# Expert pairs in three chains with repeated gate and up weights left in place, and a ninth attention tile of one unit

## The edit

- The pairs' order is no longer from both ends but in three chains, one for each gate and up buffer: pairs 0 to 10, 11 to 21 and 22 to 31, one of each in turn. Where a tile has the same expert as the tile before it in its chain, its index for gate and up is put out of bounds, and the buffer keeps what it has. The down weights are fetched as before, by an index of their own.
- The ninth attention tile has one unit: four heads of 32 query rows each lie side by side in one set of 128 partitions. Small transfers put the result in order.
- The identity matrix is loaded once for all phases, and attention waits for its constants later.
- In the decode phase four of the nine input norms come after the first key products.

```diff
                 ch.done(v.memset(coef[:, 0:1], 1.0))
                 ch.link(v.tensor_tensor(coef[:, 1:2], lexp[:, 1:2], lexp[:, 0:1], ALU.subtract))
                 v.tensor_scalar(coef[:, 1:2], coef[:, 1:2], -LAM_INIT, None, ALU.add).then_inc(lam_ready, 1)
-                for k in range(5, TILES):
-                    norm(k)
...
                     if j < STEPS:
                         score(j)
+                    if 5 + j < TILES:
+                        norm(5 + j)
                     if i == CHUNKS - 3 and b < BS:
...
 GU_RING = 3
-PAIR_ORDER = [0, 1, 2] + [p for i in range((PAIRS - 3) // 2) for p in (PAIRS - 1 - i, GU_RING + i)] + [GU_RING + (PAIRS - 3) // 2] * ((PAIRS - 3) % 2)
+CHAIN_STARTS = [sum(len(range(c, PAIRS, GU_RING)) for c in range(i)) for i in range(GU_RING)]
+PAIR_ORDER = [CHAIN_STARTS[j % GU_RING] + j // GU_RING for j in range(PAIRS)]
...
 
         flat = ps[:].rearrange("p b j -> p (b j)")
-        units = [(k, A_ORDER[k], h) for k in range(TILES) for h in range(H)]
+        SHARE = P // H
+        units = [(0, A_ORDER[0], H - 1)] + [(k, A_ORDER[k], h) for k in range(1, TILES) for h in range(H)]
...
+                sp.wait_ge(ao_cleared, 1)
                 sp.wait_ge(ao_ready, 1)
+                for h in range(H):
+                    sp.dma_start(ao[0:tail, 0, h, :], ao_first[h * SHARE:h * SHARE + tail, :]).then_inc(ao_filled, 16)
                 sp.dma_start(ao[tail:tail + BS, 0, :, :].rearrange("p h j -> p (h j)"), A["mix"][LP:LP + BS, HW:2 * HW]).then_inc(ao_filled, 16)
...
             def _(dve):
                 v = nc.vector
                 ch = Chain(dve, steps, 0)
-                dve.wait_ge(loaded, 16 * 4)
                 v.tensor_copy(ident_b[:], ident[:]).then_inc(mask_ready, 1)
-                v.tensor_copy(causal_b[:], causal[:]).then_inc(mask_ready, 1)
                 for t in range(TILES):
                     dve.wait_ge(kq_ps, t + 1)
                     v.tensor_scalar(qT[:, :, t * P:(t + 1) * P], ps[:, turn_banks(t) + 1, :].rearrange("p (h j) -> p h j", h=H), DQ ** -0.5, None, ALU.mult).then_inc(qT_ready, 1)
+                dve.wait_ge(loaded, 16 * 3)
+                v.tensor_copy(causal_b[:], causal[:]).then_inc(mask_ready, 1)
 
                 def maximum(n, c):
...
+                def norm_first():
+                    dve.wait_ge(osq_ready, 1)
+                    ch.link(v.tensor_reduce(ss[:, 0:1], osq[:, 0:1, :], AX_X, ALU.add))
+                    rsqrt(nc, ch, rn[:, 0:1], ss[:, 0:1], rt[:, 0:1], 1.0 / DV, EPS, times=1.0 - LAM_INIT)
+                    v.scalar_tensor_tensor(ao_first[:], av[:, 0, :], rn[:, 0:1], w_sub[:], ALU.mult, ALU.mult).then_inc(ao_ready, 1)
+
...
-                ch.link(v.tensor_scalar(ownr[:, PAIRS:PAIRS + GU_RING], ownr[:, PAIRS:PAIRS + GU_RING], float(NE - 1), None, ALU.min))
-                ch.link(v.tensor_scalar(ownr[:], ownr[:], float(P), lane[:], ALU.mult, ALU.add))
-                v.tensor_copy(w_row[:], ownr[:]).then_inc(own_ready, 1)
+                for c in CHAIN_STARTS:
+                    ch.done(v.tensor_scalar(ownr[:, PAIRS + c:PAIRS + c + 1], ownr[:, PAIRS + c:PAIRS + c + 1], float(NE - 1), None, ALU.min))
+                ch.sync()
+                ch.done(v.tensor_tensor(again[:, 1:SLOT_TILES], ownr[:, 1:SLOT_TILES], ownr[:, 0:SLOT_TILES - 1], ALU.is_equal))
+                ch.link(v.tensor_scalar(own_row[:], ownr[:], float(P), lane[:], ALU.mult, ALU.add))
+                ch.link(v.tensor_tensor(again[:, 1:SLOT_TILES], again[:, 1:SLOT_TILES], in_chain[:, 1:SLOT_TILES], ALU.mult))
+                v.tensor_tensor(w_row[:], own_row[:], again[:], ALU.add).then_inc(own_ready, 1)
+                v.tensor_copy(d_row[:], own_row[:]).then_inc(own_ready, 1)
 
...
+                def scores_first():
+
+                    t = A_ORDER[0]
+                    wd = (t + 1) * P
+                    for k0 in range(0, wd, 512):
+                        k1 = min(k0 + 512, wd)
+                        for h in range(H):
+                            for c in range(2):
+                                pe.matmul(score_columns(c, k0, k1)[h * SHARE:(h + 1) * SHARE, :], qT[DQ * c:DQ * (c + 1), h, t * P:t * P + SHARE], KT[DQ * c:DQ * (c + 1), h, k0:k1],
+                                          start=True, stop=k1 != wd, skip_group_check=True)
+                    for c in range(2):
+                        for h in range(H):
+                            last = pe.matmul(score_columns(c, wd - P, wd)[h * SHARE:(h + 1) * SHARE, :], ident_b[:, 0:SHARE], causal_b[:], start=False, stop=True, skip_group_check=True)
+                        last.then_inc(s_ps, 1)
+
...
+                def weigh_first(i):
+
+                    t, (j0, j1) = A_ORDER[0], groups[0][i]
+                    pe.wait_ge(wT_ready, i + 1)
+                    for j in range(j0, j1):
+                        for h in range(H):
+                            last = pe.matmul(ps[h * SHARE:(h + 1) * SHARE, AV_PS, 0:DV], wT[:, i % 2, (j - j0) * P + h * SHARE:(j - j0) * P + (h + 1) * SHARE], vals[:, j, h * DV:(h + 1) * DV],
+                                             start=(j == 0), stop=(j == t))
+                    if j1 == t + 1:
+                        last.then_inc(av_ps, 1)
+
...
-                scores(0)
+                scores_first()
...
-                                                in_offset=bass.IndirectOffsetOnAxis(ap=w_row[:, tile:tile + 1], axis=0),
+                                                in_offset=bass.IndirectOffsetOnAxis(ap=d_row[:, tile:tile + 1], axis=0),
                                                 bounds_check=NE * P - 1, oob_is_err=False).then_inc(d_loaded[j % 2], 16)
...
     c["lane_p"] = r.astype(f)[:, None]
+    in_chain = np.full(SLOT_TILES, f(NE * P))
+    in_chain[[half * PAIRS + c0 for half in range(2) for c0 in CHAIN_STARTS]] = 0
+    c["in_chain"] = np.ascontiguousarray(np.broadcast_to(in_chain, (P, SLOT_TILES)))
```

More of the change, by code:

```diff
@@ L134, in units_of, with phase_project_and_decode @@
     return range(min(a, len(UNITS)), min(b, len(UNITS)))
-def phase_project_and_decode(nc, ps, A, keep):
+def phase_project_and_decode(nc, ps, A, keep, ident):
     with ExitStack() as ctx, own_semaphores(nc) as own:
@@ L550, with phase_recurrence @@
 LEVELS = [6] * LAST + [max(1, (LP - LAST * P - 1).bit_length() - 1)]
-def phase_recurrence(nc, ps, A, keep):
+def phase_recurrence(nc, ps, A, keep, ident):
     with ExitStack() as ctx, own_semaphores(nc) as own:
@@ L566, in phase_recurrence @@
         HW = H * P
-        ident, upper, ones = sb("ident", [P, P]), sb("upper", [P, P]), sb("ones", [P, P])
+        upper, ones = sb("upper", [P, P]), sb("ones", [P, P])
         levels, pairs_t = sb("levels", [P, 7, P]), sb("pairs_t", [P, P])
@@ L631, in _ @@
             def _(sp):
-                for dst, src in ((ident[:], A["ident"]), (upper[:], A["upper"]), (ones[:], A["ones"]),
+                for dst, src in ((upper[:], A["upper"]), (ones[:], A["ones"]),
                                  (levels[:], A["levels"]), (pairs_t[:], A["pairs_t"]), (rowmask[:], A["rowmask"]),
@@ L681, in _ @@
                 ch = Chain(pool, psteps, 0)
-                pool.wait_ge(c_loaded, 176)
+                pool.wait_ge(c_loaded, 160)
                 pool.wait_ge(gate_c, 1)
@@ L736, in _ @@
                 ch = Chain(act, asteps, 0)
-                act.wait_ge(c_loaded, 176)
+                act.wait_ge(c_loaded, 160)
                 act.wait_ge(gate_a, 1)
@@ L872, in _ @@
                 ch = Chain(dve, dsteps, 0)
-                dve.wait_ge(c_loaded, 176)
+                dve.wait_ge(c_loaded, 160)
                 v.tensor_tensor(gc[:], ab[:, :, 0:H], bc(dt_bias[:].rearrange("p (o h) -> p o h", o=1), P, TILES, H), ALU.add).then_inc(gate_a, 1)
@@ L1040, in _ @@
             def _(pe):
-                pe.wait_ge(c_loaded, 176)
+                pe.wait_ge(c_loaded, 160)
                 pe.wait_ge(gate_c, 1)
@@ L1172, in _, with phase_sample_gdn @@
                         merge(t, 6)
-def phase_sample_gdn(nc, ps, A, keep, arena, all_qk):
+def phase_sample_gdn(nc, ps, A, keep, ident, arena, all_qk):
     N = BS * H
@@ L1184, in sem @@
             return own("sg_" + n)
-        ident, ones = sb("ident", [P, P]), sb("ones", [P, P])
+        ones = sb("ones", [P, P])
         state = sb("state", [P, N, DV])
@@ L1210, in phase_sample_gdn @@
         s_loaded, o_ready, stored = sem("s_loaded"), sem("o_ready"), sem("stored")
-        LOADS = 8 + BS
+        LOADS = 7 + BS
         row0 = CONV_W - 1 + LP
@@ L1223, in _ @@
                                  (w_gn[:], A["w_gnorm"].partition_broadcast(N)),
-                                 (ident[:], A["ident"]), (ones[:], A["ones"])]:
+                                 (ones[:], A["ones"])]:
                     sp.dma_start(dst, src).then_inc(loaded, 16)
@@ L1355, with phase_attention_and_mix @@
 GU_RING = 3
```

(64 more changed lines are left out.)

6 lines of the change are left out of this document (removed).

## What the kernel has to compute

```python
c, z, a, b, dq, dk, dv = split_proj(rmsnorm(x, w_norm_mix) @ w_in)
g_out = gdn_branch(c, z, a, b, ...)                    # gated delta rule, 4 heads
w = softmax(q1 @ k1.T) - lam * softmax(q2 @ k2.T)      # per head, causal for the prompt, cache for decode
a_out = rmsnorm(w @ v, w_subln) * (1 - lam_init)
x = x + concat(g_out, a_out) @ w_out
h = rmsnorm(x, w_norm_ffn)                             # then top 2 of 32 experts a row, from one group of 8
for each chosen expert e: y += weight * (silu(h @ w_gate[e]) * (h @ w_up[e])) @ w_down[e]
return rmsnorm(x + y, w_final)                         # and the new states and cache rows
```

## The kernel as it stood

| what | before |
|---|---|
| median of 3 runs | 2327.03 us |
| the profiled execution's own time | 2337.24 us |
| its span in the profile | 2335.2 us |
| mean granted TensorE clock | 0.861 |
| TensorE busy | 1699.2 us (73%) |
| VectorE busy | 1360.0 us (58%) |
| moved by DMA | 577.29 MB, mean 247 GB/s |
| from HBM read | 576.15 MB |

### Its profile

How to read it: one execution, slowest core, us unless ns; L and a number is a source line. 1 busy time by engine, 2 the same in 40 slices (tenths; PEclk the granted TensorE clock), 3 DMA queues, 4 the chain that set the end, 5 groups by cost and what they waited for, 6 DMA issues and landing times. The chain is left out here.

```text
span 2335.2 us, 20926 instructions
## 1 busy us (share of the span) xinstructions
PE 1699.2 (73%) x7692; PEld 899.8 (39%) x7692; DVE 1360.0 (58%) x1919; ACT 418.9 (18%) x1070; POOL 711.6 (30%) x564
## 2 busy tenths in 40 slices
PE   4896888888887704766767165888885399998890
PEld 2442323232333204666667144445553133333330
DVE  3798889888999136777774444565754211111116
ACT  1200000000000013233332103233431011111111
POOL 1245555564565304233322000000000343333312
PEclk8997999999996656998898557899997599999995
DMA  8478999999999943132110533010100799999986
GB/s 305 166 269 329 424 424 425 424 425 425 422 426 423 368 151 113 59 117 73 64 64 14 185 97 132 23 46 24 45 23 19 313 408 422 422 422 408 414 317 261
DMA packets 122203, 577.29 MB, mean 247 GB/s; under 512 B 25727, under 2 KB 32767, under 8 KB 76254
## 3 DMA queue, kind: packets, MB, share of 16 engines
q0 software_dynamic: 63824, 448.56, 46.7%
q1 hardware_dynamic: 58022, 127.34, 15.2%
q10 hardware_dynamic: 256, 0.07, 0.0%
HBM read 576.15 MB, written 52.15 MB: 269 GB/s over the span
## 5 line engine op out<-in xcount | busy, mean ns | idle before, releaser
L514 PE MATMUL ps<-pd_w_in,pd_xT 128*128 128x512 f32 (+1 forms) x1152 | 485.8, 576 | 0.0
L430 DVE TENSOR_TENSOR pd_keys<-pd_keys,pd_q 128x2048 f32<-128x2048 f32 x128 | 292.9, 2289 | 66.7 <-DMA pd_keys<-in_cache_k,pd_pages 66.1
L514 PEld LDWEIGHTS ps<-pd_w_in,pd_xT 128*128 128x128 f32 x1152 | 220.7, 208 | 279.5 <-issue 279.5
L437 DVE TENSOR_REDUCE pd_s<-pd_keys 128x32 f32<-128x2048 f32 x128 | 291.4, 2278 | 0.0
L291 POOL DMA_INDIRECT pd_keys<-in_cache_k,pd_pages x128 | 171.1, 1337 | 309.1 <-DVE pd_s L437 286.7
L526 PE MATMUL ps<-pd_vals,pd_w 128*32 128x512 f32 x1024 | 160.2, 709 | 122.5 <-DMA pd_vals<-in_cache_v,pd_pages 93.5
L298 POOL DMA_INDIRECT pd_vals<-in_cache_v,pd_pages x128 | 208.8, 1632 | 96.9 <-PE ps L526 39.3
L1491 POOL DMA_DIRECT2D scr_hn<-am_hn x9 | 6.1, 676 | 516.6 <-DVE am_hn L1615 516.6
L2056 PE MATMUL ps<-arena,ex_xT 128*64 128x512 f32 x704 | 156.8, 598 | 0.0
L2085 PE MATMUL ps<-ex_w_d,ex_hhT 128*64 128x512 f32 x512 | 127.4, 643 | 31.1 <-issue 29.9
L343 ACT ACTIVATE pd_out<-ps 128x512 f32<-128x512 f32 (+1 forms) x72 | 38.9, 543 | 558.1 <-PE ps L514 558.1
(11 more groups left out here) (380 smaller groups left out, 2584.7 us busy)
## 6 DMA issues: line engine op xcount, KB each, us to landing
gd_cs<-scr_proj SPq DMA_DIRECT2D x36, 768.0 KB
scr_ys<-ex_y SPq DMA_DIRECT2D x64, 256.0 KB, 8.0
scr_proj<-pd_out SPq DMA_DIRECT2D x63, 256.0 KB, 7.2
pd_w_in<-in_w_in SPq DMA_DIRECT2D x7, 2048.0 KB, 17.9
pd_x<-in_x SPq DMA_DIRECT2D x9, 512.0 KB, 5.5
x<-scr_proj SPq DMA_DIRECT2D x1, 4608.0 KB
am_x<-in_x SPq DMA_DIRECT2D x9, 512.0 KB, 3.6
scr_hn<-am_hn POOLq DMA_DIRECT2D x9, 512.0 KB, 3.1
```

The lines of the kernel that those rows point to most:

```text
L430: v.tensor_tensor(keys[:, j % RING], keys[:, j % RING], bc(q[:, b:b + 1, :], P, CHUNK, HW), ALU.mult).then_inc(k_mult, 1)
L437: v.tensor_reduce(s[:, b % 2, CHUNK * i:CHUNK * (i + 1), :], keys[:, j % RING].rearrange("p a (c j) -> p a c j", j=DQ), AX_X, ALU.add).the ...
L514: last = pe.matmul(ps[:, 4 + u % 4, 0:wd], xT[:, t, c * P:(c + 1) * P], w_in[:, n % NW, c, 0:wd], start=(c == 0), stop=(c == KD - 1))
```

## Expected

In the experts DMA and TensorE were both near their limit; with fewer fetches TensorE alone would bound the stage. Sum: 22 + 3 + 13 + 3 = 41 us off 2327, so 2286 us, range 2263 to 2309.

## On the chip

Change in run time: -3.8%.

The changed kernel takes 2239.34 us, the median of 4 runs (2235.19 to 2243.19), against 2327.61 us (4 runs, 2322.43 to 2337.4). The ratio is 0.9616, with a 95% interval of 0.958 to 0.9652: 88 us less, where 41 were forecast.

A forecast was written before the change was run, and what follows sets the result against it.

The forecast's parts named there:

- The experts, forecast 22 + 3 us: Experts' stage: about 15 fetches go, 31 MB; TensorE becomes the limit, giving about 22 of 30.4 us idle, plus 3 us.
- The window that the prediction went by, 2040 to 2080 us: Experts' stage: TensorE busy 35.94 of 40 us at full granted clock, DMA share 1.01, read as both near their limit.
- The 3 us for filling the rings: Experts' stage: about 3 us more saved in the filling of the rings, beside the 22 us of TensorE's gaps.
- Attention's beginning, forecast 13 us: Ninth attention tile: one unit for four drops six of eight maxima and about 27 of 44 transposes; 13 us off.
- stay in number: Attention's ninth tile: the score and value matmuls were taken to remain as many with one unit as with four.
- The serial chain that the prediction feared: Attention's lone unit runs serially with five small transfers behind it; about 8 us cost in the case against.
- The decode phase, forecast zero: Decode: four norms moved behind the first key products probably filled a wait for the query; zero, some microseconds either way.
- The identity, forecast 3 us: Attention's beginning: no longer waiting for the identity gives about 3 us.
- The other side: Whole kernel: TensorE's gaps come from its own chain's order, lone unit and norms cost time; about 2345 us, slower 0.03.
- The moved norms, priced there at 10 us of delay: Decode, in the case against: the four moved norms delay the phase by about 10 us.

## Afterwards

### Why the prediction was wrong: one term counted in part, two waits not read

The time came out at 2239 us, below the range of 2263 to 2309, and the gain at 88 us for 41. The sign was right, and so was the mechanism in the experts; in attention and in the decode phase a wait was read wrongly. The main cause of the outcome lies in three places: 37 us in the experts' stage, 37 in attention's beginning and 13 in the decode phase, each read in the trace of a kernel with the change there put back. They make 87 us. By the times the same three kernels ran 29, 34 and 13 us longer than the kernel after, each uncertain by some 11 to 13 us.

**The experts, forecast 22 + 3 us, measured 37.** The mechanism was right. Some 15 fetches of 2 MB were to go; 17 were skipped, and one tile more was fetched, so that the queue moved 32.5 MB less. DMA was the reason for TensorE's gaps: with the chains kept and all fetches back, the idle time ahead of the down matmuls went from 5.0 to 38.5 us, and with the old order as well it was 30.2 us, where the stage took 403.3 us instead of 366.3. TensorE then is the limit, as forecast: it is busy 361.3 of 366.3 us, although the DMA share is still 0.91 over the stage and 1.00 in single windows. The step that failed is the size: only the gaps were counted. The granted clock falls behind some of the gaps, and a down matmul that runs there takes 1058 ns instead of 599 and counts as busy. Over the stage the down matmuls were busy 129.4 us with the gaps and 118.4 us without them, beside 25.2 us of idle time. A sign of these 11 us was on the page before: a mean of 643 ns for the down matmuls against 598 for the gate and up matmuls of the same shape. The window that the prediction went by, 2040 to 2080 us, hid it, for its clock reads 1.00, while that of the whole stage was 0.97. By the Trainium skill, in "TensorE: Matmul & The Clock Gate", the section "What's actually happening", the array runs at 1.2 GHz after idleness and at 2.4 GHz when busy; the trace agrees, with 1058 ns at a granted clock of 0.50 and 599 at 1.00. The 3 us for filling the rings didn't come: the first expert rows to the first down matmul took 22.1 us before and after.

The chains by themselves lessened the gain: with all fetches they took 413.2 us and the old order 403.3. One tile more is fetched at the third chain's beginning, 3.1 MB or some 7 us at 421 GB/s by estimate; how much the order of the pairs adds stays open. Skipping gives 47 us and the chains take 10.

**Attention's beginning, forecast 13 us, measured 37 in the trace and 34 by the times.** Two steps failed. First, the prediction put TensorE's 14.4 us of waiting for the first weights down to the four units; it never asked what VectorE itself was waiting for. It stood 16.13 us at the memset of a routing table, for constants that are needed only a tile later, because the wait for them stood in its program ahead of the first weights. The change moves that wait back; its description says so, but the prediction priced only the identity there. With the wait alone put back the kernel took 17 us more (12.8 in the trace). Second, the score and value matmuls "stay in number", but a matmul of 32 columns isn't a matmul of 128: the matmuls of four heads overlap in the array, and 72 records of value matmuls, of 420 ns each, took 4.3 us together, where 73 of 300 ns took 11.6 at full width. The Trainium skill says so in "TensorE: Matmul & The Clock Gate", in the part "Packing small matmuls — row/col tiling": small matmuls in different tiles of the array run at the same time, with 2.38 times the speed measured for three of 32 columns each. Here it is 2.7 times for four (11.6 to 4.3 us), although the granted clock was lower, 0.67 to 0.73 in those 20 us against 0.83 to 1.00 in the run with full width. With the four units alone put back the kernel took 20 us more. The serial chain that the prediction feared is there: TensorE waits 9.1 us for the transfers of the lone unit's result (four new ones; the fifth was there before), 4.5 more than in the same place before. It takes back little.

**The decode phase, forecast zero, measured 13 us.** The prediction read a window (50 to 100 us) in which VectorE was busy 30.97 of 50 us as slack in front of the query, in which four norms cost nothing. The list of waits says otherwise: of the 19 idle us in that window 17.1 were the norms' own waits, for squares and for the turn of the tile before,

```profile
...
DVE pd_sq L105 <- ACT ps L331: 11.0, 3, 5.1
DVE pd_xn L392 <- PE ps L502: 6.1, 4, 4.3
```

and they stood at the head of VectorE's queue. The query had been sent for at 52.0 us with 7.1 us to land; the first key product began at 85.0 us, behind 28 us of the four norms, half waiting and half work. With the norms put back alone it went from 57.9 to 82.7 us, the phase ended 13.1 us later, and the kernel took 13 us more. Half of the 25 us gained at the beginning is lost again by the phase's end.

**The identity, forecast 3 us.** From the phase before (its first matmul on the states) to attention's first maximum it took 60.7 us before and 55.3 after, and 55.2 to 56.6 in the other six kernels with one identity. TensorE's first wait there fell from 12.0 us, for the constants, to 7.7. No kernel had the identity alone put back, so that these 4 to 5 us aren't isolated.

**The other side.** That TensorE's gaps come from its own order, which would have made the kernel slower, is refuted: with the same order of pairs the idle time ahead of the down matmuls was 38.5 us with all fetches and 5.0 without the repeated ones. The moved norms, priced there at 10 us of delay, saved 13.

### What to carry to other kernels

An idle engine ahead of an instruction isn't slack until the list of waits says what it waits for. VectorE worked its program in order here, so a wait for something not needed yet stopped all that stood behind it, and moving a wait or a norm was worth as much as removing work (17 and 13 us, against 20 for the units). When DMA makes gaps in TensorE's work, count the slower matmuls around the gap beside the gap: a mean above that of a like group without gaps shows them. When work of fewer rows is packed, ask whether the array runs the narrow matmuls at the same time, rather than count instructions.

### What the runs showed of the hardware

- A gather whose indices are out of bounds still counts: the software queue had 63824 packets in the kernels before, after, and in the two with all fetches. What the page counts as read from HBM doesn't follow the skip either: 576.15 MB before, and 575.93 both after and with all fetches, where the queue moved 32.5 and 35.6 MB more. The queue's time did fall, from 48.0% of 2274.2 us with all fetches in the old order (1092 us) to 45.9% of 2233.4 us (1025): 66 us of all 16 engines for 32.5 MB, somewhat less than the 77 that they take at 421 GB/s. What the skipped rows cost was not measured by itself.
- Behind some of TensorE's gaps its granted clock fell to 0.50, and a matmul of 599 ns took 1058. In the experts' stage that added 11 us of busy time to 25 us of gaps.
- While gathers from HBM ran, the DMA engines of this one core moved 422 to 426 GB/s for nine slices of 58 us in a row (the fifth to the thirteenth of the 40 on the page of the kernel before):

```profile
...
GB/s 305 166 269 329 424 424 425 424 425 425 422 426 423 368 151 113 59 117 73 64 64 14 185 97 132 23 46 24 45 23 19 313 408 422 422 422 408 414 317 261
```

  The Trainium skill, in "DMA: Bandwidth & Descriptors", the section "Where 436 GB/s comes from", gives a ceiling of 435 GB/s beside about 358 as a core's share of a stack that two cores draw on, and says that the lower one binds for transfers from HBM. Here, with one core alone, the measurement agrees with the ceiling and not with the lower figure.
